# Transposes and state products of an S5 branch set at other points between the projection matmuls, with the ScalarE copies that follow them

**Profiler page.** How to read it: one execution, slowest core, us unless ns; L and a number is a source line. 1 busy time by engine, 2 the same in 40 slices (tenths; PEclk the granted TensorE clock), 3 DMA queues, 4 the chain that set the end, 5 groups by cost and what they waited for, 6 DMA issues and landing times.

```text
span 2307.5 us, 36242 instructions
## 1 busy us (share of the span) xinstructions
PE 2211.5 (96%) x13866; PEld 2002.4 (87%) x13866; DVE 1103.5 (48%) x1871; ACT 874.3 (38%) x1668; POOL 313.4 (14%) x482
## 2 busy tenths in 40 slices
PE   8999999999899999999999999899999998889997
PEld 6799999999788998887888888799999998878885
DVE  5658988989434453224311122334444444552223
ACT  5543333333445352223322222455565564442221
POOL 1422121220101000001000000222222121010001
PEclk9999999999899999999999999999999999999998
DMA  7724443443634334224233333444444446344223
GB/s 266 228 78 114 112 110 99 123 113 99 211 109 147 109 102 169 74 82 147 81 103 98 97 118 104 123 145 136 133 127 144 134 138 226 108 134 164 83 73 137
DMA packets 177114, 294.11 MB, mean 127 GB/s; under 512 B 25444, under 2 KB 104976, under 8 KB 173584
## 3 DMA queue, kind: packets, MB, share of 16 engines
q1 hardware_dynamic: 132720, 159.32, 23.4%
q0 software_dynamic: 25312, 93.57, 13.2%
q10 hardware_dynamic: 19008, 40.18, 4.5%
HBM read 244.40 MB, written 48.61 MB: 127 GB/s over the span
## 4 chain that ended last, share of the span: by engine, by line
PE 90%; DMA 3%; ACT 3%; DVE 2%; issue 1%; SPq 0%; POOL 0%; ACTq 0%; POOLq 0%
PE PS L206 15%; PE PS L207 14%; PE PS L208 14%; PE PS L1398 11%; PE PS L1399 11%; PE PS L1400 11%; PE PS L536 1%; PE PS L797 1%; PE PS L531 1%; PE PS L1119 1%; PE PS L826 1%; PE PS L1585 1%; PE PS L1587 1%; PE PS L1586 1%; PE PS L1147 1%
## 5 line engine op out<-in xcount | busy, mean ns | idle before, releaser
L206 PE MATMUL PS<-XH,WH 128*128 128x320 f32 x2336 | 738.6, 316 | 5.2 <-ACT EST L1691 2.1
L208 PE MATMUL PS<-XH,WL 128*128 128x320 f32 x2336 | 724.9, 310 | 0.0
L207 PE MATMUL PS<-XL,WH 128*128 128x320 f32 x2336 | 724.8, 310 | 0.0
L188 DVE SCALAR_TENSOR_TENSOR WL<-RAW,vec,WH 128x256 fp32r<-128x256 f32 (+1 forms) x608 | 285.6, 530 | 520.1 <-ACT WH L174 515.6
L1398 PE MATMUL PS<-WH,XH 128*128 128x512 f32 x1168 | 456.2, 391 | 4.8 <-DVE WL L183 1.8
L206 PEld LDWEIGHTS PS<-XH,WH 128*128 128x128 f32 x2336 | 441.9, 189 | 16.0 <-issue 8.2
L1399 PE MATMUL PS<-WL,XH 128*128 128x512 f32 x1168 | 454.9, 390 | 0.0
L1400 PE MATMUL PS<-WH,XL 128*128 128x512 f32 x1168 | 454.9, 389 | 0.0
L207 PEld LDWEIGHTS PS<-XL,WH 128*128 128x128 f32 x2336 | 442.0, 189 | 0.2
L208 PEld LDWEIGHTS PS<-XH,WL 128*128 128x128 f32 x2336 | 441.4, 189 | 0.0
L174 ACT ACTIVATE WH<-RAW,vec 128x256 fp32r<-128x256 f32 (+1 forms) x608 | 281.6, 533 | 345.0 <-DMA RAW<-in_w_kv_dram 176.9
(11 more groups left out here) (305 smaller groups left out, 2090.5 us busy)
## 6 DMA issues: line engine op xcount, KB each, us to landing
RAW<-in_w_in_a_dram SPq DMA_DIRECT2D x64, 512.0 KB, 3.8
RAW<-in_w_in_b_dram SPq DMA_DIRECT2D x64, 512.0 KB, 3.8
RAW<-in_w_kv_dram SPq DMA_DIRECT2D x48, 512.0 KB, 3.6
RAW<-in_w_out_a_dram SPq DMA_DIRECT2D x32, 512.0 KB, 3.8
RAW<-in_w_out_b_dram SPq DMA_DIRECT2D x32, 512.0 KB, 3.8
scratch_in_a<-EST ACTq DMA_DIRECT2D x32, 320.0 KB, 3.6
RAW<-in_w_glu_dram SPq DMA_DIRECT2D x24, 384.0 KB, 3.3
scratch_in_b<-EST ACTq DMA_DIRECT2D x26, 320.0 KB, 3.4
```

Source lines behind the costliest of these rows:

```text
L188: ins = eng.scalar_tensor_tensor(out=wview(WL, slot, ph)[:, kt, :], in0=wview(RAW, slot, ph)[:, kt, :], scalar=vec[:, g:g + 1], in1=wview( ...
L206: pe.matmul(acc, wh, xh, start=first, stop=False)
L207: pe.matmul(acc, wh, xl, start=False, stop=False)
L208: return pe.matmul(acc, wl, xh, start=False, stop=last)
```

**Timings so far.**

| what | value |
|---|---|
| median of 3 runs | 2311.0 us (2309.28 to 2312.25) |
| profiled execution, its own time | 2309.28 us |
| span of its profile | 2307.5 us |
| mean granted TensorE clock | 0.987 |
| PE (TensorE matmul) busy | 2211.5 us, 96% |
| DVE (VectorE) busy | 1103.5 us, 48% |
| ACT (ScalarE) busy | 874.3 us, 38% |
| POOL (GpSimd) busy | 313.4 us, 14% |
| chain that ended last | PE 90%, DMA 3%, ACT 3%, DVE 2%, issue 1% |

**Task.**

```python
def layer_a(x, h0, mk, mv, w_in, w_out, ...):
    hn = rms_norm(x, g_pre)
    u, gate, mq, mg = _split_proj(hn @ w_in)      # 2048 -> 4096 columns
    y, h_last = s5_scan(u.reshape(bsz, l, SSM_GROUPS, SSM_GROUP), h0, ...)
    y = jax.nn.gelu(y...)
    y = y * jax.nn.sigmoid(y @ w_glu + b_glu)
    a_out = y * jax.nn.silu(gate)
    ...

def s5_scan(u, h0, ...):                           # per group: 16 inputs, 64 complex states
    bu = einsum(b_bar, u)
    h[t] = a_bar * h[t-1] + bu[t]
    y = real(einsum(cmat, h)) + d * u
```

**Change tried.** On TensorE, `turn_bv` goes from before the last quarter of unit 1 to before unit 2; the first part of `products_v` from before the third quarter of unit 2 to before unit 3; the second part from before the last quarter of unit 2 to before the third quarter of unit 3. On ScalarE, `copy_wv` goes from behind `second` (beside unit 1) to behind the weight split beside unit 2, and `copy_v` from beside unit 2 to beside unit 3. The instructions and their waits are the same.

```diff
-            aux = {0: [turn_c], 4: [products_lags]}
-            inside = {(1, 3): turn_bv, (2, 2): lambda: products_v(0), (2, 3): lambda: products_v(1)}
-
-            def at(x):
-                return lambda q: inside[x, q]() if (x, q) in inside else None
-
+            aux = {0: [turn_c], 2: [turn_bv], 3: [lambda: products_v(0)], 4: [products_lags]}
             for x in range(8):
                 for f in aux.get(x, ()):
                     f()
                 n = i * 2 + 1 + x // 4
-                unit_stationary(pe, ph, (i * 2 + 1 + x // 4) * 4 + ph.first + x % 4, x % 4, n, at(x))
+                unit_stationary(pe, ph, (i * 2 + 1 + x // 4) * 4 + ph.first + x % 4, x % 4, n,
+                                (lambda q: products_v(1) if q == 2 else None) if x == 3 else None)
             products_y()
@@ ssm_act, second()
                 ins.then_inc(s_bb, 1)
-                copy_wv()
+
@@
-            return [early, second, copy_v, None, lags, None, None, None, late]
+            return [early, second, copy_wv, copy_v, lags, None, None, None, late]
```

**Forecast.** The prediction took TensorE as the limit where the change acts, with no instruction added or removed. Its terms, 0 us of new wait and 0 us saved, six times, gave 2311.0 us, range 2308.5 to 2314.0.

**Effect.** Run time went up by 0.8%.

The changed kernel takes 2329.9 us as the median of four runs (2327.28 to 2333.99), the kernel before 2311.6 us beside it: a ratio of 1.008, 95% interval 1.0059 to 1.0099, so 18.3 us slower. The profiled execution took 2331.71 us, its span is 2330.0 us, the mean granted clock 0.982 (0.987 before).

The account below looks back on a forecast made before the run.

Parts of the forecast that it names:

- VectorE's scan stands behind its split of unit 6 ... so the scan stays: VectorE: that split needs ScalarE's, started at 260.64; the second product's copy ends earlier, by about 256.6, so no scan delay.
- the prediction's own replay: Second iteration: second product from 254.4 to 255.7, ScalarE's 0.77 us copy done by about 256.6, lag products at about 259.3.
- the largest wait of the loop: TensorE, six iterations: its largest wait on another engine of the loop, for VectorE at the iteration's end, 1.8 us in all.
- The replay of TensorE's own work: TensorE, second iteration: first product starts at 249.6, second at 254.4, lag products at about 259.3, as at 259.51 before.
- ScalarE and the banks cost nothing: Banks emptied two or three microseconds later, but bank 0 wanted again only behind the lag products; 0 us of new wait.
- The strongest way to a slower kernel: Late weight load holds ScalarE's split of unit 5; copies and emptying about 3 us late, six times: 2329 us; slower 0.08.
- the sum: Six iterations: 0 us of new wait and 0 us saved in each, no instruction added or removed.

**Why the prediction was wrong.**

The prediction was 2311.0 us and no change, with a range up to 2314.0; measured were 2329.9 us.

**The cause.** Moving the second part of the input products (`products_v`) later delays VectorE's scan by 2.1 us, and the chain from there to TensorE's last products of the iteration had only half a microsecond to spare. With that part alone moved, and everything else as before, the kernel took 2328.8 us (1.006 of before); with everything else moved and that part one quarter of a unit earlier it took 2312.75 us (1.0001); one quarter later it took 2346.6 us (1.0129). With the change TensorE waits 1.5 us for the scanned states in each of six iterations, and behind the wait its granted clock is at half for part of the next 32 matmuls (the state part of the output products), which take 6.29 us in place of 4.55. The two make 1.67 + 1.74 = 3.41 us per iteration, 20.5 us in the profiled execution.

**The step that failed: "VectorE's scan stands behind its split of unit 6 ... so the scan stays".** The prediction held the scan back until a split that comes after the late copy, and so put its delay at nothing. The scan does not stand there. VectorE's list is

```python
return [tables, output_products, None, first, second, third, fourth, None, late]
```

and `first`, the scan's first piece, is the fourth entry: it runs beside unit 3, behind the split of unit 5. The text ahead of the prediction puts `first`, `second` and `third` beside units 4 to 6, and they run beside units 3 to 5. By that error the late copy, which the prediction put at about 256.6 us, seemed to end 4 us before even ScalarE's part of that split (at 260.64). The trace of before shows the true place: VectorE ends the split of unit 5 and starts the scan at 254.54 us, five microseconds before the lag products at 259.51. With the scan in that place the prediction's own replay gives the delay: 256.6 against 254.54 is 2.1 us, and 2.11 was measured. VectorE's own rows, which show this, were not among those that the prediction was built on.

**The room that was never measured.** Even with the right place, the question is how much later the scan may end. The kernel before answers it in three rows of VectorE: the scan starts at 254.54, the last padded state is copied at 291.47 and takes 0.30 us,

```profile
291.47 0.30 DVE L700 COPY FA<-FA 64x64 f32<-64x64 f32 x2
```

and the state part of the output products on TensorE starts at 292.25. That is 0.48 us of room. The scan takes 37.2 us both before (254.54 to 291.77) and after (261.34 to 298.56), so each microsecond of a later start beyond that room is one of waiting. The prediction took the largest wait of the loop, 1.8 us in all, as a sign of slack; it only says how long TensorE waited, not how close the next wait was.

**The replay of TensorE's own work was right.** It put the first part of the input products 23.9 us behind the turn of C and the lag products where they had been. Measured were 23.89 (254.27 against 230.38) and, for the lag products, 33.76 (264.14) against 33.75 before. ScalarE's copy ended 2.8 us ahead of them (261.31), as forecast with 2.7. The lag products really do not wait, but they are not the only reader of that copy: the scan reads it too.

**ScalarE and the banks cost nothing, as was argued.** With the transposes, the first part and the order of the copies as in the change, but the second part one quarter earlier, the time is that of before. The banks are emptied 2.2 us later in the iteration with the change (30.81 us behind the turn of C in place of 28.58), and TensorE waits for ScalarE nowhere in the loop.

**The strongest way to a slower kernel** was put at 2329 us, near what came, but for another reason: a late weight load holding ScalarE. After the change ScalarE makes that split at 249.24 us without a wait for a load. The number fits by luck: three microseconds in each of six iterations were assumed, and 3.41 came from another wait and the clock.

**The clock had no term in the sum.** About half of the loss in the profiled execution, 10.4 of 20.5 us, is the clock. With six useless matmuls put into the wait, which take up most of it, the idle time was 0.16 us, the products took 4.61 us in every iteration, and the span was 2320.7 us against 2330.8 of the changed kernel, 8.9 us of it in the six iterations. In the medians the difference was 5.5 us, so the size of this half is less sure than the wait.

**What to carry to other kernels.**

When a producer is moved later, list every reader of its result, and for each, on its own engine's timeline, take the time between the end of its chain and the first instruction that needs it: that room, here 0.5 us behind a chain of 37 us on another engine, is all that the move may use before it costs time. An engine at 96% busy with no waits to speak of does not show how near a wait is. And a short wait of TensorE can cost about twice its length, if the granted clock falls behind it: here 1.67 us became 3.41.

**What the runs showed of the hardware.**

A wait of 1.5 us on TensorE, between matmuls without a gap, was followed by a granted clock of 0.50 in all six iterations of the changed kernel, and the next 32 matmuls took 1.74 us longer. The fall came after TensorE was at work again (in the second iteration, whose wait ended at 298.62 us, it was 1.00 up to 299.25 and 0.50 from 299.50 on). It is not certain to come: with the second part alone moved, the same wait had it in four iterations and not in two (6.29 against 4.61 us). What decides between them was not settled. Idle times of 0.16 us, in the kernel with six added matmuls in the wait, were not followed by it in any of six iterations.

Each fp32 matmul written with 128 x 128 weights and 80 columns is two records in the trace, 0.11 us apart: 12 added matmuls are 24 records, and 2.7 us.
